# One modulation stage folded into the attention's projection, and norm and split fused ahead of two mixers

## The chip, the cores and the metric

The kernel runs on one core of a Trainium2 chip. The metric is the device time of one execution in microseconds; of three executions the median is taken.

## The reference, cut to what matters

Two blocks run one after the other on one sequence of 256 tokens with 1024 channels; the second block carries 256 context tokens beside it, so its tensors are 512 wide. All values are float32. Three parts of it are touched.

The attention of the first block ends in a projection that is added to the residual stream: `x = x + o @ w_out`.

Each layer of the second block has a modulation, made from two condition vectors (one for the context, one for the tokens) with a weight of 1024 x 6144:

```python
m = silu(cond) @ w + b                      # six parts of 1024 for each of the two
h = rmsnorm_2(x, g) * (1 + m[1]) + m[0]     # ahead of the mixer: scale and shift per channel
```

The even mixer (layer 0) multiplies h by `w_in`: 40 output tiles of 128 columns, and 32 columns more that are the raw step sizes of the state-space scan, `dt = softplus(h @ w_dt + dt_bias)`. The odd mixer (layer 1) takes the 256 tokens in column-major order of their 4 x 64 grid, multiplies h by its own `w_in`, of which the first eight weight tiles make the values, and goes on with a gated recurrence.

## The kernel before, in words

Channels lie on the 128 partitions, in KD = 8 tiles; tokens run along the free dimension: T = 256, T2 = 512, and SEGS = 2 segments (context, tokens). All large weights form one stream of tiles of 128 x 1024 floats (512 KB), which SyncE loads in order into a ring of 12 slots; a slot is refilled as soon as its consumer says so. The program is a row of blocks. In each block every engine has its own instruction list, written out by hand, and the engines meet only in semaphores; between blocks there is a barrier of all engines, but weights of the blocks behind are already in the ring.

Where float32 accuracy is kept with fast matmuls, an operand is split into a rounded part (`hi`, a cast by ScalarE) and the rest (`lo`, a subtraction by VectorE), and `product_of_parts` (L250 to L252) makes three matmuls of each pair: hi hi, hi lo, lo hi. Plain float32 matmuls (norm sums, modulation, step sizes, the attention's projection) appear as two records each.

The norm (`norm_scalar`, `norm_tensor`, `mod_norm_vector`, `mod_norm_shift`) goes: eight squares on ScalarE (L130), eight matmuls with ones on TensorE (L139), a square root on ScalarE (L132), a reciprocal on VectorE (L1209), then for each of the 16 pieces of 256 columns a scaling on VectorE (L1213, signal `made`) and a shift on ScalarE (L1228, signal `ready`).

`linear_residual` is the attention's projection: eight output tiles of eight matmuls each (L977), each in its own PSUM bank, and an addition on VectorE behind each (L985).

`modulation` is a block of its own ahead of the even mixer. ScalarE makes the SiLU of the condition (L1184), TensorE makes eight groups of four matmuls (L1139): the condition, padded to 32 columns, is the stationary operand, 512 weight columns move, and the four matmuls of a group write the four 32-row strips of one PSUM bank. Then comes a copy (L1186), four transposes (L1146), and the bias and the gains on VectorE (L1156 to L1163). This makes the first of twelve such results; with it the first two parts of layer 0 are known, which the even mixer's norm needs. The other results are made inside `even_in`, two groups behind each of the first four output tiles and one behind each of the next 32.

`even_in` makes the even mixer's product. After the norm ScalarE casts all of h (L1381), VectorE subtracts (L1480, signal `h_split`). TensorE first makes the step sizes, 32 matmuls with h as the stationary operand and 32 moving columns (L1304), then waits for all eight `h_split`, then goes through 40 output tiles in four PSUM banks. The weights are split in half tiles, three buffers deep (L1341 on ScalarE, L1443 on VectorE); the first three are split between the norm's steps: on ScalarE behind the square root, on VectorE behind the scalings. The first 16 tiles are pairs of value and gate of a convolution with 31 taps; its taps are spread over the rest of the block, half of them as scalings on ScalarE with additions on GpSimd (L1372, L1432), half on VectorE (L1471), from the sixth pair on.

`odd_mixer` begins in the same way, with the shift written to another buffer in column-major order for the token half, then the casts (L2757) and subtractions (L2856), and a wait for all eight before the first matmul of the value phase, which goes through eight steps of 24 matmuls, one weight tile each; the weight tiles are split three deep (L2749, L2843).

Of the kernel before, what the change touches and what calls it, by code (L numbers as in the profile page):

```python
# [7 lines left out]
F32 = mybir.dt.float32  # L8
# [4 lines left out]
ALU = mybir.AluOpType  # L13
# [3 lines left out]
P = 128  # L17
# [439 lines left out]
def nsa(k, x, gain_kv, gain_q, pos, rope, gate_w_in, cmp_w1_in, cmp_small_in, masks_in):  # L457
# [6 lines left out]
    first, o_slots = k.take(20), k.take(8)  # L464
# [5 lines left out]
    with local:  # L470
# [486 lines left out]
        linear_residual(k, "attn_out", o_slots, attn, KD, T, x, x_cols=slice(0, T))  # L957


def linear_residual(k, name, first, inp, kt, n, x, x_cols):  # L960

    nc = k.nc
    per = kt // TILES
    with stage_semaphores(nc, name, "product", "added") as (product, added), \
            nc.Block(name=name, no_gpsimd_drain=True) as block:

        @block.sync
        def _(sp):
            k.refill(sp, first, KD * per, product, per=per)

        @block.tensor
        def _(pe):
            for m in range(KD):
                for c in range(per):
                    w = k.slot(pe, first + m * per + c)
                    for t in range(TILES):
                        mm = pe.matmul(k.ps[:, m, 0:n], w[:, t, :], inp[:, c * TILES + t, :],  # L977
                                       start=(c + t == 0), stop=(c == per - 1 and t == TILES - 1))
                mm.then_inc(product, 1)

        @block.vector
        def _(dve):
            for m in range(KD):
                dve.wait_ge(product, m + 1)
                dve.tensor_tensor(x[:, m, x_cols], k.ps[:, m, 0:n], x[:, m, x_cols], ALU.add)  # L985

# [8 lines left out]
def out_tiles(w):  # L995

    kk, m = w.shape
    return w.reshape(kk // P, P, m // P, P).transpose(2, 1, 0, 3).reshape(m // P, P, -1, TILES * P).transpose(0, 2, 1, 3).reshape(-1, P, TILES * P)


def first_block_stream(a):
# [19 lines left out]
    out.append(out_tiles(a["w_out_b"][0].reshape(HEADS, HD, D)[PAIRED_HEADS].reshape(-1, D)))  # L1021
# [146 lines left out]
def modulation(k, cond, padded, bias, mods, weights, gains):  # L1168


    nc = k.nc
    with nc.sbuf_tensor("mod_rows", [P, MOD_RUN], F32) as rows, \
            stage_semaphores(nc, "mod", "activated", "product", "taken", "turned") as sems, \
            nc.Block(name="modulation", no_gpsimd_drain=True) as block:
        activated, product, taken, turned = sems
        first = k.take(KD * MOD_PER)

        @block.sync
        def _(sp):
            k.refill(sp, first, KD * MOD_PER, product, per=MOD_PER)  # L1180

        @block.scalar
        def _(act):
            act.activation(padded[:, :, 0:2], cond, ACT.Silu).then_inc(activated, 1)  # L1184
            act.wait_ge(product, KD)
            act.copy(rows[:, :], k.ps[:, 0, :]).then_inc(taken, 1)  # L1186

        @block.tensor
        def _(pe):
            pe.wait_ge(activated, 2)  # L1190
            for t in range(KD):
                def w(i):
                    return k.slot(pe, first + t * MOD_PER + i)[:, :, :].rearrange("p a f -> p (a f)")

                mod_product(k, pe, padded, w, 0, t).then_inc(product, 1)
            pe.wait_ge(taken, 1)
            mod_turn(k, pe, rows, 2).then_inc(turned, 1)

        @block.vector
        def _(dve):  # L1200
            dve.memset(padded[:, :, 2:], 0.0).then_inc(activated, 1)
# [1993 lines left out]
```

## Time and profile before

| | us |
|---|---|
| median of three executions | 2676.66 (2675.87 to 2685.55) |
| the profiled execution's own time | 2677.42 |
| its span in the profile | 2675.7 |
| TensorE busy | 2243.2 |
| VectorE busy | 1680.9 |
| ScalarE busy | 1344.0 |
| GpSimd busy | 289.1 |

The span runs from the first to the last recorded instruction, so the execution's own time is a little longer. Busy shares are means over stages that have different limits: a stage is read from its own timeline. A timeline row is: start, duration of the merged instructions, engine (PE is TensorE, PEld its weight loads, DVE is VectorE, ACT is ScalarE), line, operation, what it writes and reads, the shape, the count, and in brackets how long the engine sat idle before and what released it. The granted clock is a share of 2.4 GHz: 0.50 is the 1.2 GHz level.

### The profile page before, as it was taken

How to read it: one execution, taken by the hardware profiler on the slowest of the kernel's cores; microseconds unless marked ns; L12 is line 12 of the kernel's file. 1: busy time of each engine (PE TensorE's matmuls, PEld its weight loads, DVE VectorE, ACT ScalarE, POOL GpSimd, SP SyncE). 2: the span in 40 equal slices, each digit the busy share in tenths (PEclk: the TensorE clock that was granted, in tenths of full speed). 3: DMA queues.
4: the chain of work that ended last, by engine and by line, in shares of the span. 5: the costliest groups of instructions: out<-in, count | busy, mean ns of one | idle time of the engine just before them, and what ended most of it. 6: DMA issues, size and time to landing. Idle time of an engine off the chain costs nothing. (4 is left out here: it accounts for less than half of the span.)

```text
span 2675.7 us, 36524 instructions
## 1 busy us (share of the span) xinstructions
PE 2243.2 (84%) x12204; PEld 1831.6 (68%) x12204; DVE 1680.9 (63%) x2773; ACT 1344.0 (50%) x2101; POOL 289.1 (11%) x355
## 2 busy tenths in 40 slices
PE   3999789889986988886889689998398987599994
PEld 3999666679973656555757567776287775477773
DVE  4674235367523259995655369997437774489994
ACT  2663215256423245544443358786447661378883
POOL 0000000000000157552400001100000000001000
PEclk8999999999997989887999789999598898799997
DMA  5444331234434645430002169998222121399992
GB/s 195 150 164 177 113 109 51 89 121 165 173 108 157 242 176 202 175 134 9 1 32 72 55 251 391 388 387 341 87 87 72 56 72 55 122 351 393 394 395 88
DMA packets 126954, 454.78 MB, mean 170 GB/s; under 512 B 13792, under 2 KB 17504, under 8 KB 126688
## 3 DMA queue, kind: packets, MB, share of 16 engines
q1 hardware_dynamic: 115872, 413.14, 41.3%
q0 software_dynamic: 10944, 39.85, 3.9%
q8 instruction: 80, 1.31, 0.2%
q14 instruction: 58, 0.48, 0.1%
HBM read 431.97 MB, written 20.97 MB: 169 GB/s over the span
## 5 line engine op out<-in xcount | busy, mean ns | idle before, releaser
L2340 DVE TENSOR_TENSOR moe_w_lo<-ring,moe_w_hi 128x1024 fp32r<-128x1024 f32 x384 | 462.6, 1221 | 62.5 <-ACT moe_w_hi L2278 57.5
L2278 ACT CAST moe_w_hi<-ring 128x1024 fp32r<-128x1024 f32 x384 | 399.0, 1049 | 148.0 <-PE ps L252 120.7
L250 PE MATMUL ps<-ffn_h_hi,ffn_w_hi 128*128 128x256 f32 x704 | 205.2, 291 | 33.0 <-DVE ffn_h_lo L369 17.3
L250 PE MATMUL ps<-moe_w_hi,moe_own 128*128 128x512 f32 x512 | 214.3, 419 | 12.1 <-DVE moe_own L2347 11.1
L251 PE MATMUL ps<-moe_w_lo,moe_own 128*128 128x512 f32 x512 | 205.2, 401 | 0.0
L252 PE MATMUL ps<-moe_w_hi,moe_own 128*128 128x512 f32 x512 | 205.1, 400 | 0.0
L251 PE MATMUL ps<-ffn_h_lo,ffn_w_hi 128*128 128x256 f32 x704 | 201.9, 287 | 0.0
L252 PE MATMUL ps<-ffn_h_hi,ffn_w_lo 128*128 128x256 f32 x704 | 201.7, 286 | 0.0
L359 DVE TENSOR_TENSOR ffn_w_lo<-ring,ffn_w_hi 128x1024 fp32r<-128x1024 f32 x132 | 155.3, 1218 | 69.9 <-ACT ffn_w_hi L326 69.9
L326 ACT CAST ffn_w_hi<-ring 128x1024 fp32r<-128x1024 f32 x132 | 131.3, 1046 | 126.6 <-PE ps L252 70.5
L250 PE MATMUL ps<-even_h_hi,even_w_hi 128*128 128x512 f32 x320 | 141.1, 441 | 44.1 <-DVE even_w_lo L1443 43.9
L250 PEld LDWEIGHTS ps<-ffn_h_hi,ffn_w_hi 128*128 128x128 f32 x704 | 137.7, 196 | 40.0 <-issue 39.8
L1432 POOL TENSOR_TENSOR h<-rstd,h 128x241 f32<-128x241 f32 (+14 forms) x120 | 88.7, 760 | 648.2 <-ACT rstd L1372 640.2
L2190 POOL DMA_INDIRECT moe_got<-token_rows,moe_idx x32 | 44.6, 1393 | 919.0 <-DVE moe_idx L2335 919.0
L1471 DVE SCALAR_TENSOR_TENSOR h<-sq,cols,h 128x241 f32<-128x241 f32 (+14 forms) x240 | 138.8, 638 | 4.9
L251 PEld LDWEIGHTS ps<-ffn_h_lo,ffn_w_hi 128*128 128x128 f32 x704 | 138.0, 196 | 0.0
L252 PEld LDWEIGHTS ps<-ffn_h_hi,ffn_w_lo 128*128 128x128 f32 x704 | 137.8, 196 | 0.0
L251 PE MATMUL ps<-even_h_lo,even_w_hi 128*128 128x512 f32 x320 | 133.2, 416 | 0.0
L252 PE MATMUL ps<-even_h_hi,even_w_lo 128*128 128x512 f32 x320 | 133.1, 416 | 0.0
L250 PEld LDWEIGHTS ps<-moe_w_hi,moe_own 128*128 128x128 f32 x512 | 98.3, 192 | 44.9 <-DVE moe_own L2347 14.9
L250 PEld LDWEIGHTS ps<-even_h_hi,even_w_hi 128*128 128x128 f32 x320 | 65.3, 204 | 92.1 <-DVE even_w_lo L1443 54.7
L1443 DVE TENSOR_TENSOR even_w_lo<-ring,even_w_hi 128x512 fp32r<-128x512 f32 x80 | 68.0, 883 | 75.0 <-ACT even_w_hi L1341 73.2
(455 smaller groups left out, 5497.7 us busy)
## 6 DMA issues: line engine op xcount, KB each, us to landing
ring<-in_weights SPq DMA_DIRECT2D x766, 512.0 KB, 5.3
expert_rows<-moe_y POOLq DMA_DIRECT2D x32, 512.0 KB, 7.0
token_rows<-moe_token_rows SPq DMA_DIRECT2D x6, 512.0 KB, 2.6
sq<-in_cmp_w SPq DMA_DIRECT2D x1, 2048.0 KB
both<-in_x SPq DMA_DIRECT2D x1, 1024.0 KB, 5.8
both<-in_context SPq DMA_DIRECT2D x1, 1024.0 KB, 8.1
out<-both SPq DMA_DIRECT2D x1, 1024.0 KB, 4.8
cols<-in_cols SPq DMA_DIRECT2D x1, 720.5 KB, 9.2
```

Of the source, the lines that this page charges most:

```text
L250: pe.matmul(out, w_hi, x_hi, start=start, stop=False)
L251: pe.matmul(out, w_hi, x_lo, start=False, stop=False)
L252: return pe.matmul(out, w_lo, x_hi, start=False, stop=stop)
L326: act.copy(w_hi[:, j % WB, half], w).then_inc(w_rounded, 1)
L359: tt = dve.tensor_tensor(w_lo[:, j % WB, half], k.ring[:, (first + 2 * j + half) % RING], w_hi[:, j % WB, half], ALU.subtract)
L1432: pool.tensor_tensor(o, of, o, ALU.add)
L1443: dve.tensor_tensor(w_lo[:, g % WB], k.ring[:, at_slot[n] % RING, half * HALF:(half + 1) * HALF, :], w_hi[:, g % WB], ALU.subtract).then_i ...
L1471: dve.scalar_tensor_tensor(o, i, ftaps[:, m, j:j + 1], o, ALU.mult, ALU.add)
L2190: pool.indirect_dma_start(out=got[:, s, :], out_offset=None, in_=rows_hbm, in_offset=bass.IndirectOffsetOnAxis(ap=idx[:, s:s + 1], axis=0) ...
L2278: act.copy(w_hi[:, j % WB].rearrange("p h f -> p (h f)"), k.slot(act, first + GU + j, e).rearrange("p a f -> p (a f)")).then_inc(w_rounded, 1)
L2340: dve.tensor_tensor(w_lo[:, j % WB].rearrange("p h f -> p (h f)"), k.ring[:, (first + GU + j) % RING].rearrange("p a f -> p (a f)"), w_hi[ ...
```

## The change

- The block `modulation` is gone. Its SiLU, 32 matmuls, copy, transposes and additions are in `linear_residual`, behind each of the eight output tiles' matmuls; the padded condition and the rows have small buffers of their own there, the output tiles take six banks in turn, and two banks are the modulation's. Its 16 weight tiles are moved in the stream between the projection's. The SiLU is made again in `even_in` for the later groups, behind the casts of h.
- Ahead of both mixers the norm no longer writes a shifted h. VectorE writes h without its shift; ScalarE adds the shift while it rounds (`mod_norm_high`), and VectorE makes (h + shift) - hi in one instruction (`mod_norm_split`), tile by tile, one tile behind the scalings. The column-major order of the odd mixer is made by these two writes. TensorE waits for one tile of h at a time in the first step, not for all eight.
- The first three weight splits stand between the squares and the square root on ScalarE, and ahead of the reciprocal on VectorE.
- The step sizes are made ahead of the third output tile as 32 rows with the 512 tokens moving (8 matmuls), the shift's part by 8 matmuls with 2 moving columns; VectorE adds it, and ahead of the seventh output tile four transposes bring the rows to the old layout.

The diff, cut to its core:

```diff
 def linear_residual(...):
+            for m in range(KD):
+                for i in range(PER):                      # PER = 1 + MOD_PER = 3 weight tiles
+                    at = first + m * PER + i
+                    if i < 2:
+                        sp.wait_ge(mod_used if i else product, m + 1)
+                    sp.dma_start(k.ring[:, at % RING], k.weights[at + RING]).then_inc(k.landed[at % RING], 16)
...
+            act.activation(padded[:, :, 0:2], cond, ACT.Silu).then_inc(mod_ready, 1)
+            act.wait_ge(mod_used, KD)
+            act.copy(rows[:, :], k.ps[:, MOD_BANK, :]).then_inc(mod_taken, 1)
...
             for m in range(KD):
+                if m >= BANKS:
+                    pe.wait_ge(added, m - BANKS + 1)
+                w = k.slot(pe, first + m * PER)
+                for t in range(TILES):
+                    mm = pe.matmul(k.ps[:, m % BANKS, 0:n], w[:, t, :], inp[:, t, :], start=(t == 0), stop=(t == TILES - 1))
                 mm.then_inc(product, 1)
+                if m == 0:
+                    pe.wait_ge(mod_ready, 2)
...
+                mod_product(k, pe, padded, parts, MOD_BANK, m).then_inc(mod_used, 1)
+            pe.wait_ge(mod_taken, 1)
+            mod_turn(k, pe, rows, TURN_BANK).then_inc(mod_turned, 1)
...
-def modulation(k, cond, padded, bias, mods, weights, gains):
...
+def mod_norm_root(k, act, norm, x, meanwhile):
+    for t in range(KD):
+        act.activation(k.sq[:, t, :], x[:, t, :], ACT.Square).then_inc(norm[0], 1)
+    meanwhile()
+    act.wait_ge(norm[1], 1)
+    act.activation(k.root[:, :], k.ps[:, NORM_BANK, :], ACT.Sqrt, scale=1.0 / D, bias=k.eps[:, 0:1]).then_inc(norm[2], 1)
+
+def mod_norm_high(k, act, shift, made, h_hi, rounded, by_column=False):
+    for t in range(KD):
+        for j in range(SEGS):
+            act.wait_ge(made, t * SEGS + j + 1)
+            act.activation(segment(h_hi, t, j, by_column), token_order(k, t, j, by_column), ACT.Identity,
+                           bias=shift[:, t, j:j + 1]).then_inc(rounded, 1)
+
+def mod_norm_split(k, dve, norm, x, gain, shift, made, rounded, h_hi, h_lo, h_split, by_column=False):
+    dve.wait_ge(norm[2], 1)
+    dve.reciprocal(k.rstd[:, :], k.root[:, :])
+    dve.drain()
+    for t in range(KD + 1):
+        if t < KD:
+            for j in range(SEGS):
+                own = slice(j * T, (j + 1) * T)
+                dve.scalar_tensor_tensor(k.h[:, t, own], x[:, t, own], gain[:, t, j:j + 1], k.rstd[:, own],
+                                         ALU.mult, ALU.mult).then_inc(made, 1)
+        if t:
+            for j in range(SEGS):
+                dve.wait_ge(rounded, (t - 1) * SEGS + j + 1)
+                last = dve.scalar_tensor_tensor(segment(h_lo, t - 1, j, by_column), token_order(k, t - 1, j, by_column),
+                                                shift[:, t - 1, j:j + 1], segment(h_hi, t - 1, j, by_column), ALU.add, ALU.subtract)
+            last.then_inc(h_split, 1)
...
 even_in, TensorE:
-                pe.wait_ge(ready, KD * SEGS)
-                for tt in range(TT):
+                def step_sizes():
                     for t in range(KD):
-                        mm = pe.matmul(k.ps[:, 6, tt * 32:(tt + 1) * 32], k.h[:, t, tt * P:(tt + 1) * P], dt_w[:, t, :],
-                                       start=(t == 0), stop=(t == KD - 1))
-                mm.then_inc(dt_product, 1)
-                pe.wait_ge(h_split, KD)
+                        pe.matmul(k.ps[0:32, 6, :], dt_w[:, t, :], k.h[:, t, :], start=(t == 0), stop=(t == KD - 1))
+                    for t in range(KD):
+                        mm = pe.matmul(k.ps[0:32, 5, 0:SEGS], dt_w[:, t, :], shift[:, t, :], start=(t == 0), stop=(t == KD - 1))
+                    mm.then_inc(dt_across, 1)
...
                 for n in range(NM):
+                    if n == 2:
+                        step_sizes()
+                    if n == 6:
+                        turn_sizes()
...
+                            if n == 0:
+                                pe.wait_ge(h_split, t + 1)
...
 even_in, ScalarE:
+                mod_norm_root(k, act, norm, x, first_splits)
+                mod_norm_high(k, act, shift, made, h_hi, rounded)
+                act.activation(padded[:, :, 0:2], cond, ACT.Silu).then_inc(mod_ready, 1)
...
 odd_mixer, TensorE:
-                    pe.wait_ge(h_split, KD)
                     for t in range(KD):
+                        pe.wait_ge(h_split, t + 1)
...
 odd_mixer, VectorE:
-                    mod_norm_vector(k, dve, norm, x, (0, 1), gain, T2, made)
                     for n in range(WB):
                         split(n)
...
+                    mod_norm_split(k, dve, norm, x, gain, shift, made, rounded, h_hi, h_lo, h_split, by_column=True)
```

## Rows read from the trace of the kernel before

**Rows 1.** The page, part 1: busy time, share of span, instructions.

```profile
PE 2243.2 (84%) x12204; PEld 1831.6 (68%) x12204; DVE 1680.9 (63%) x2773; ACT 1344.0 (50%) x2101; POOL 289.1 (11%) x355
```

**Rows 2.** Timeline, 823 to 839 us: the modulation's block (start, duration, engine, line).

```profile
823.21 1.28 ACT L1184 ACT_TABLE_LOAD   x1 [5.83 <-PEq L51]
824.77 9.63 PE L1139 MATMUL ps<-ring,xbc 128*32 128x512 f32 x60 [7.91 <-ACT xbc L1184]
...
834.82 1.05 PE L1139 MATMUL ps<-ring,xbc 128*32 128x512 f32 x4 [0.42 <-DMA ring<-in_weights]
...
837.96 0.18 DVE L1163 TENSOR_TENSOR gains<-gains,cols 128x16 f32<-128x16 f32 x1
838.85 4.26 ACT L130 ACTIVATE sq<-both 128x512 f32<-128x512 f32 x8 [2.35 <-PEq L51]
```

**Rows 3.** Timeline, 498 to 528 us: the attention's projection.

```profile
498.95 27.86 PE L977 MATMUL ps<-qn,ring 128*128 128x256 f32 x128 [1.48 <-PEq L51]
...
526.85 0.42 DVE L985 TENSOR_TENSOR both<-ps,both 128x256 f32<-128x256 f32 x1 [3.03 <-PE ps L977]
```

**Rows 4.** Timeline, 848 to 883 us: head of the even mixer.

```profile
848.40 0.69 ACT L132 ACTIVATE root<-ps,eps 128x512 f32<-128x512 f32 x1 [3.99 <-PE ps L139]
...
852.55 6.42 DVE L1213 SCALAR_TENSOR_TENSOR h<-both,gains,rstd 128x256 f32<-128x256 f32 x16
853.07 6.49 ACT L1228 ACTIVATE h<-h,mods 128x256 f32<-128x256 f32 x16 [2.44 <-DVE h L1213]
858.89 1.89 DVE L1443 TENSOR_TENSOR even_w_lo<-ring,even_w_hi 128x512 fp32r<-128x512 f32 x3
...
859.62 13.86 PE L1304 MATMUL ps<-cols,h 128*128 128x32 f32 x64 [11.25 <-ACT h L1228]
...
860.70 4.90 DVE L1480 TENSOR_TENSOR even_h_lo<-h,even_h_hi 128x512 fp32r<-128x512 f32 x8
...
873.29 0.77 PE L250 MATMUL ps<-even_h_hi,even_w_hi 128*128 128x512 f32 x1
...
881.04 1.92 PE L1139 MATMUL ps<-ring,xbc 128*32 128x512 f32 x16
```

**Rows 5.** Windows: length, busy (instructions) by engine, granted clock, DMA share, GB/s.

```profile
499.00:527.00 28.00, 27.81 (x128) 24.15 (x128) 3.12 (x8) 0.00 (x0) 0.00 (x0) 1.00 0.38 132
859.00:873.20 14.20, 13.59 (x64) 13.59 (x64) 6.60 (x11) 4.82 (x10) 0.00 (x0) 0.50 0.12 38
882.00:900.00 18.00, 18.00 (x101) 11.36 (x94) 3.96 (x6) 4.37 (x6) 0.00 (x0) 1.00 0.87 319
900.00:940.00 40.00, 40.00 (x200) 27.11 (x199) 9.44 (x17) 16.20 (x26) 12.55 (x20) 1.00 0.76 277
1020.00:1060.00 40.00, 39.22 (x181) 26.01 (x180) 39.18 (x55) 22.64 (x39) 30.92 (x40) 0.94 0.56 208
```

**Rows 6.** Timeline, 1902 to 1941 us: head of the odd mixer.

```profile
1902.82 4.26 ACT L130 ACTIVATE sq<-both 128x512 f32<-128x512 f32 x8 [15.16 <-PEq L51]
...
1913.19 0.69 ACT L132 ACTIVATE root<-ps,eps 128x512 f32<-128x512 f32 x1 [4.80 <-PE ps L139]
...
1923.67 3.49 DVE L2843 TENSOR_TENSOR hg_w_lo<-ring,hg_w_hi 128x1024 fp32r<-128x1024 f32 x3
...
1932.03 0.80 PE L250 MATMUL ps<-hg_w_hi,hg_h_hi 128*128 128x512 f32 x1 [18.88 <-DVE hg_h_lo L2856]
...
1934.73 0.17 DVE L2868 TENSOR_SCALAR hg_lbs<-hg_lbs 128x8 f32<-128x8 f32 x1
...
1939.61 1.05 ACT L2749 CAST hg_w_hi<-ring 128x1024 fp32r<-128x1024 f32 x1 [8.38 <-PE ps L252]
```

**Rows 7.** Groups by line and form: count, busy us, mean ns, idle before.

```profile
L2210 PE MATMUL ps<-moe_tok,moe_onehot 128*128 128x2 f32 x96 | 14.0, 238 | 7.4 <-DVE moe_onehot L2330 7.4
L721 PE MATMUL ps<-ident,sc 128*64 128x128 f32 x16 | 3.1, 275 | 0.0
L3002 DVE SCALAR_TENSOR_TENSOR both<-ps,mods,both 128x256 f32<-128x256 f32 x8 | 3.9, 484 | 26.8 <-PE ps L2985 26.8
```

More of the change, by code:

```diff
@@ L1165, in mod_keep @@
     return last
-def modulation(k, cond, padded, bias, mods, weights, gains):
[L1171 to L1201, printed above, removed]
-            dve.wait_ge(turned, 1)
-            mod_keep(k, dve, 0, 2, bias, mods, weights, gains)
 def mod_norm_vector(k, dve, norm, x, segs, gain, n, made):
@@ L1373, in scale_taps, with first_splits @@
                         sc.then_inc(tap_scaled, 1)
-                norm_scalar(k, act, norm, x, T2)
-                for g in range(WB):
-                    split(g)
-                mod_norm_shift(k, act, (0, 1), shift, made, ready)
-                act.drain()
-                for t in range(KD):
-                    act.copy(h_hi[:, t, :], k.h[:, t, :]).then_inc(rounded, 1)
+                def first_splits():
+                    for g in range(WB):
+                        split(g)
+                mod_norm_root(k, act, norm, x, first_splits)
+                mod_norm_high(k, act, shift, made, h_hi, rounded)
+                act.activation(padded[:, :, 0:2], cond, ACT.Silu).then_inc(mod_ready, 1)
                 for m in range(KD):
@@ L2617, in odd_mixer @@
             PR, TURN, ATT, STATE, OUT = (0, 1, 2), 3, 4, (5, 6), 7
-            with stage_semaphores(nc, "odd", *NORM_SEMS, "made", "ready", "rounded", "h_split", "used", "w_rounded", "w_split",
+            with stage_semaphores(nc, "odd", *NORM_SEMS, "made", "rounded", "h_split", "used", "w_rounded", "w_split",
                                   "lb1", "lb2", "lb3", "v_made", "v_kept", "taken", "logged", "kx_made", "cum", "expd", "rels",
@@ L2749, in split, with first_splits @@
                             act.copy(w_hi[:, n % WB], k.slot(act, in_slots + n)).then_inc(w_rounded, 1)
-                    norm_scalar(k, act, norm, x, T2)
-                    for n in range(WB):
-                        split(n)
-                    mod_norm_shift(k, act, (0, 1), shift, made, ready, col_major=True)
-                    act.drain()
-                    for t in range(KD):
-                        act.copy(h_hi[:, t, :], H[:, t, :]).then_inc(rounded, 1)
+                    def first_splits():
+                        for n in range(WB):
+                            split(n)
+                    mod_norm_root(k, act, norm, x, first_splits)
+                    mod_norm_high(k, act, shift, made, h_hi, rounded, by_column=True)
                     act.wait_ge(lb1, 1)
@@ L2850, in _ @@
                     lw.then_inc(lb1, 1)
-                    mod_norm_vector(k, dve, norm, x, (0, 1), gain, T2, made)
                     for n in range(WB):
                         split(n)
-                    for t in range(KD):
-                        dve.wait_ge(rounded, t + 1)
-                        dve.tensor_tensor(h_lo[:, t, :], H[:, t, :], h_hi[:, t, :], ALU.subtract).then_inc(h_split, 1)
+                    mod_norm_split(k, dve, norm, x, gain, shift, made, rounded, h_hi, h_lo, h_split, by_column=True)
                     dve.memset(att[:, :, :, :], 0.0)
@@ L3106, in second_block @@
             padded = xbc[:, XBC - 2, 0:KD * MOD_CG].rearrange("p (t r) -> p t r", t=KD)
-            modulation(k, col("cond").rearrange("p (t s) -> p t s", s=2), padded, col("mod_b"), mods, weights, gains)
-            even_in(k, x, col, gains[:, 0, 0], part(0, 0), zs, xbc, dt, padded, col("mod_b"), mods, weights, gains)
+            even_in(k, x, col, gains[:, 0, 0], part(0, 0), zs, xbc, dt, cond, padded, bias, mods, weights, gains)
             ssd(k, col, tri, dt, zs, xbc)
```

118 lines of the change are left out of this document (77 added, 41 removed).

## The prediction

> **What bounds the kernel now.** Read first the page's busy shares [rows 1]: no engine bounds the whole program, TensorE least wrongly with 84% busy, so the change has to be priced stage by stage. Second, the timeline of the small stage that makes the first sixth of the modulation [rows 2]. The reader is to see that it runs alone: from its first instruction at 823.21 to the first square of the next stage at 838.85, 15.64 us, VectorE and ScalarE do next to nothing. Third, the timeline of the attention's output projection [rows 3]: 27.86 us of matmuls without a gap, one 0.42 us addition behind the last. Its window [rows 5] shows TensorE at a granted clock of 1.00 (the 2.4 GHz level) and DMA at 0.38 of its share. Fourth, the heads of the two mixers [rows 4, 6]. In the even mixer the root is ready at 849.09 (call it s); then come the reciprocal and 16 scalings, ScalarE's shift, the weight split, the rounding and the subtraction, each waiting for the whole of the one before. h is split at 865.60, but TensorE is in the 64 step-size records until 873.48 (0.2166 us each, at a clock of 0.50, the 1.2 GHz level [rows 5]); the first product starts at s + 24.2 and the first output tile is done when the modulation's matmuls follow it at 881.04, s + 31.95. In the odd mixer s is 1913.88 and the first product starts at 1932.03, s + 18.15, released by h_lo. Last, the windows [rows 5]: from 882 to 940 TensorE is busy all the time, so until about the tenth output tile what it gains or loses moves everything behind it. Later VectorE is (39.18 of 40.00 us), but its tap work starts from tiles that TensorE makes, so it shifts with them.
>
> **Modulation out of its own stage.** Removed: 15.64 us [rows 2]. Even_in's first square then stands where the stage's first instruction stood; the gap between blocks is the same kind before and after.
> Added to the projection: 8 groups of four matmuls in 32-column strips. In the even mixer two groups of the same form took 1.92 us [rows 4], 0.96 each, so 7.7 us, all on TensorE's path. Ends: 11.1 us, what 64 such records took in the old stage with a slow clock and DMA waits (824.77 to 835.87 [rows 2]), and 5.7, from the dense windows [rows 5]: tiles 0 to 3 carry two groups each and 40 records at 18.00 / 101, 7.1 us, later tiles one group and 32 records at 0.2, 6.4, so a group is 0.7. I take 7.7 because it is the same instruction at the same clock. The tail (copy, turn, bias) ran from 835.87 to 838.14 in the old stage: 2.27 us, now open again; the last addition (0.46 us behind the last product) goes under it. Sum 7.7 + 2.27 - 0.46 = +9.5.
> Costed at nothing: the SiLU with its table load and the memset, under the first tile's 3.5 us of products (27.86 / 8); uncovered they would be at most 1.6 us (823.21 to 824.77). The wait on the bank that tiles 6 and 7 reuse: the addition it needs is six tiles old. The DMAs: SP now issues 24 refills here instead of 8 (the 16 of the old stage are moved here, none is new), waiting in turn for product and modulation. A ring of 12 holds the first four tiles' three weights each; the fifth's are asked for from tile one's end and needed four tiles, some 17 us, later. 1.5 MB per 4.4 us is 350 GB/s, and [rows 5] show 319 sustained in 18 us with TensorE never waiting. The feed-forward stage behind has its norm to run before it needs its weights. The stage and the projection together: -15.64 + 9.5 = -6.1.
>
> **Head of the even mixer.** The squares and the sum: TensorE comes from a longer pause than before, as in the odd mixer. There the stretch from first square to root is 11.06 us [rows 6], here 10.24 [rows 2, 4]: +0.8 (ends -2, if TensorE stayed fast, and +4, if it stayed slow for all of it).
> The weight splits (1.89 us of VectorE) go into that stretch, where VectorE waits; ScalarE's three casts stand before the square root now: its 4.26 us of squares leave 6.8 of the 11.06 us [rows 6] for them and a table load (1.28 [rows 2]). If not covered, 1.9. VectorE's memset of the padding falls into the same wait.
> After s: 3.46 us to the first scaling (849.09 to 852.55), then 16 scalings and 16 subtractions of 256 columns. The scalings run at 6.42 / 16 = 0.401 each [rows 4]; the new subtraction is the same kind of instruction with another output type, so 0.401 again (ends 0.31, half of a 512-column subtraction at 4.90 / 8 = 0.61, and 0.49 [rows 7]). So 32 x 0.401 = 12.8, h is split at s + 16.3, and the last tile's three matmuls end 0.7 to 1.3 later, at either clock; 1.1 taken. First output tile at s + 17.45 instead of s + 31.95: -14.5. ScalarE's rounding (6.49 / 16 = 0.41 each [rows 4]) lies under the next two scalings (0.80), since a subtraction follows one tile behind. The SiLU behind the rounding ends at about s + 16.8, under the same tile; the table load that it needs falls where ScalarE waited for TensorE.
> The step sizes as rows: now 8 matmuls of 512 columns with 32 output rows, 8 of 2 columns, and four transposes, all in the TensorE-bound stretch. One strip group above, 512 columns wide, took 0.96, so 8 x 0.96 = 7.7. The 2-column ones: 16 records of at most 14.0 / 96 = 0.146 [rows 7], 2.3 at most; half taken, 1.2. Transposes 4 x 0.19 = 0.8 [rows 7]. Sum +9.7 (ends 7.5 and 12). VectorE's additions behind them (the row shift, then the biased logs) wait for matmuls that TensorE issued before the tile VectorE has just used, and come after it has freed the banks, so nobody waits for them.
> Even head: +0.8 - 14.5 + 9.7 = -4.0.
>
> **Head of the odd mixer.** The splits (3.49 us) go ahead of the reciprocal. The first tile of h is ready after 3.45 + 4 x 0.401 + 0.40 + 0.49 (the latent half is written with a stride; the strided row at 0.49 is [rows 7]), about s + 6.05 with the release, instead of s + 18.15: -12.1. TensorE needs 7.6 us for the first step (1932.03 to 1939.61) and VectorE makes a tile every 1.7, so only the first is waited for. Late next would be the fourth weight split: VectorE ends the norm at s + 17.0, the memsets and small operations take 2.9 (1931.97 to 1934.90), the split 1.2, so s + 21.1. TensorE wants it after that step and two dense ones (24 records, 6.4 - 0.96 = 5.4 each [rows 4, 5]), at s + 24.5. Three microseconds of cover.
>
> **Sum.** -6.1 - 4.0 - 12.1 = -22.2 us against the profiled execution's 2677.42 (span 2675.7 and 1.7 around it). That execution is 0.8 above the median of 2676.66, so the forecast in medians is 2654.5.
>
> **Rivals.**
> A, the handshake: VectorE waits for ScalarE in every tile of the split instead of running ahead. Then each tile pays a scaling and two roundings in the open, up to 0.40 + 2 x 0.41 = 1.2 us [rows 4]; 8 x 1.2 = 10 us in the even head, nothing much in the odd one: 2664.7. For it: two waits per tile where one pass ran through; against: 0.80 us of other work covers 0.49 us, and in the old head the rounding chain kept up.
> B, the odd head's start is given back, because weight splits queue behind the longer norm: 2654.5 + 12.1 = 2666.6. For it the 3 us margin; against, it would have to be missed by 15.
> C, the slower side: the clock. After the idle head TensorE starts the first tile in groups of three matmuls that each wait for VectorE, and stays at 1.2 GHz. An output tile with its groups costs the 7.1 us of above in tiles 1 to 3 and 6.4 behind, at the full clock [rows 5]; at half the clock each costs as much again, and so do the row matmuls. Tiles 1 and 2 with the 9.7 give +24 and eat the whole gain; held through tile 4 it is 7.1 x 3 + 9.7 + 6.4 = +37, 2691. For it: the stretch ahead of the first tile was at 0.50 throughout, with TensorE at work in 13.59 of its 14.20 us [rows 5]. Against: the dense products behind that were at 1.00 within one tile (882 to 900), and tile 1 here is just as dense.
> The Trainium skill speaks for C: "TensorE: Matmul & The Clock Gate", section "Loop structure matters more than you think", calls a loop with a wait ahead of each matmul the bad case, which runs at the lower clock. By that rule the first tile is slow and the tiles behind it recover; taken alone it costs the last group and a part of tile 1, as tile 0 before paid 7.75 us where 24 dense records are about 5.4 (6.4 less a group), so +2.3 and 2656.8, inside the forecast's own spread; no row of this kernel shows such a paced tile.
> D, the terms at their friendly ends (norm -2, subtractions at 0.31, row matmuls 7.5): about -9, 2646.
>
> **Numbers.** 0.5% of 2676.66 is 13.4 us, about what a measurement here tells from no change: under 2663.3 is faster, over 2690 slower. The forecast with its own spread of 2648 to 2661 has 0.72, A 0.11, B 0.06, C 0.04, D and beyond 0.07. A lies at the border and counts half: faster 0.84, same 0.12, slower 0.04. The range 2645 to 2666 leaves out C, most of B and the outer part of D.
>
> **What would show it.** After: no instructions between the final norm and the next square but a block's gap; the projection's stage about 37 us long, its matmuls without DMA waits; the first even product 6 us behind the root and the modulation's first group 17.5 behind it; eight row matmuls in the third tile at about 1 us each; the odd mixer's first product 6 us behind its root, its steps not waiting for weight splits; the taps still filling VectorE, only earlier. Wrong if a wait for h_hi stands ahead of the new subtractions (A), if TensorE waits for hg_w_lo in the value phase (B), or if the granted clock is under 1.00 in the tiles behind the first (C).

## The result, and the profile after

The changed kernel takes 2654.85 us (median of six, 2647.91 to 2658.89) against 2678.8 for the kernel before on the same chip: a ratio of 0.9906, interval 0.9887 to 0.9925. The forecast was 2654.5. The profiled execution took 2654.4 with a span of 2652.6, 23.1 us less than before. When this kernel was measured again (last experiment), one of six executions took 5527.86 us; it counts in that median and not in the ratio.

First the page's part 1. The engines' totals stand nearly where they stood [rows 1]: the time didn't come from less work.

```profile
PE 2239.4 (84%) x12176; PEld 1819.5 (69%) x12176; DVE 1689.0 (64%) x2793; ACT 1338.7 (50%) x2086; POOL 290.6 (11%) x355
```

Second, the timeline of the projection, answering to [rows 3]. Behind each 16 records of products stands a group of eight in 32-column strips; then come the copy, the turn and the gains, and at 540.30 the next block begins. Behind the first row no products and no group of TensorE have a wait in brackets.

```profile
499.94 3.69 PE L994 MATMUL ps<-qn,ring 128*128 128x256 f32 x16 [1.47 <-PEq L51]
...
503.56 1.07 PE L1174 MATMUL ps<-ring,attn_out_cond 128*32 128x512 f32 x8
...
504.55 3.72 PE L994 MATMUL ps<-qn,ring 128*128 128x256 f32 x16
508.20 1.06 PE L1174 MATMUL ps<-ring,attn_out_cond 128*32 128x512 f32 x8
...
537.22 0.59 ACT L985 COPY attn_out_rows<-ps 128x512 f32<-128x512 f32 x1 [35.81 <-PE ps L1174]
...
539.26 0.17 DVE L1198 TENSOR_TENSOR gains<-gains,cols 128x16 f32<-128x16 f32 x1
540.30 1.99 ACT L326 CAST ffn_w_hi<-ring 128x1024 fp32r<-128x1024 f32 x2 [2.50 <-PEq L291]
```

Third, the timeline of the even mixer's head, answering to [rows 4]. The root is ready at 843.39; the first product comes 6.07 behind it, the first tile's end 17.18 (860.57). VectorE's scalings and subtractions follow one another without a bracket. Ahead of the third tile's products stand the eight row matmuls (16 records, 7.03 us as they overlap) and the 2-column ones (0.64).

```profile
832.55 4.26 ACT L1241 ACTIVATE sq<-both 128x512 f32<-128x512 f32 x8 [5.85 <-PEq L51]
...
842.70 0.69 ACT L1244 ACTIVATE root<-ps,eps 128x512 f32<-128x512 f32 x1 [4.34 <-PE ps L139]
...
848.44 0.88 DVE L1268 SCALAR_TENSOR_TENSOR even_h_lo<-h,mods,even_h_hi 128x256 fp32r<-128x256 f32 x2
849.23 0.88 DVE L1263 SCALAR_TENSOR_TENSOR h<-both,gains,rstd 128x256 f32<-128x256 f32 x2
849.46 0.77 PE L250 MATMUL ps<-even_h_hi,even_w_hi 128*128 128x512 f32 x1 [6.80 <-DVE even_h_lo L1268]
...
858.87 0.50 PE L250 MATMUL ps<-even_h_hi,even_w_hi 128*128 128x512 f32 x1 [0.62 <-DVE even_h_lo L1268]
...
860.57 1.92 PE L1174 MATMUL ps<-ring,xbc 128*32 128x512 f32 x16
...
869.83 7.03 PE L1346 MATMUL ps<-h,cols 128*32 128x512 f32 x16
...
876.70 0.64 PE L1348 MATMUL ps<-mods,cols 128*32 128x2 f32 x16
877.27 0.50 PE L250 MATMUL ps<-even_h_hi,even_w_hi 128*128 128x512 f32 x1
```

Fourth, windows of the same stretch, with the columns of [rows 5]. TensorE goes through the first output tile at the pace at which VectorE hands over tiles of h, 1.58 us each; call it the paced tile. The granted clock is at the 1.2 GHz level for its first 5.3 us, and at 2.4 GHz from then on.

```profile
849.40:854.70 5.30, 5.24 (x10) 2.99 (x11) 5.30 (x14) 2.93 (x7) 0.00 (x0) 0.50 0.00 0
854.70:860.50 5.80, 4.29 (x15) 2.25 (x13) 4.91 (x13) 4.42 (x9) 0.00 (x0) 0.98 0.00 0
...
877.30:900.00 22.70, 22.70 (x118) 15.06 (x117) 5.77 (x10) 4.23 (x7) 0.00 (x0) 1.00 0.65 240
```

Fifth, the odd mixer's head, answering to [rows 6]: the root ends at 1897.46, the first product starts 6.17 behind it. The fourth and fifth weight splits are the two instructions of the row at 1918.06; the step that needs the fourth starts at 1922.90 without a wait.

```profile
1896.77 0.69 ACT L1244 ACTIVATE root<-ps,eps 128x512 f32<-128x512 f32 x1 [2.41 <-PE ps L139]
...
1903.63 0.80 PE L250 MATMUL ps<-hg_w_hi,hg_h_hi 128*128 128x512 f32 x1 [6.91 <-DVE hg_h_lo L1268]
...
1918.06 2.35 DVE L2911 TENSOR_TENSOR hg_w_lo<-ring,hg_w_hi 128x1024 fp32r<-128x1024 f32 x2
...
1922.90 0.39 PE L250 MATMUL ps<-hg_w_hi,hg_h_hi 128*128 128x512 f32 x1
```

The whole difference, by stretches between such rows of the two traces (us; "first tap" is ScalarE's first tap scaling, at 920.25 and 907.02; the "projection product" is the odd mixer's first behind its value phase, at 1979.36 and 1951.98):

| stretch | before | after | difference | forecast |
|---|---|---|---|---|
| projection: first product to next block's first instruction | 29.27 | 40.36 | +11.1 | +9.5 |
| the modulation's own block | 15.64 | 0 | -15.6 | -15.6 |
| even: first square to root | 10.24 | 10.84 | +0.6 | +0.8 |
| even: root to first tile's end | 31.95 | 17.18 | -14.8 | -14.5 |
| even: first tile's end to first tap | 39.21 | 46.45 | +7.2 | +9.7 |
| odd: first square to root | 11.06 | 11.50 | +0.4 | 0 |
| odd: root to first product | 18.15 | 6.17 | -12.0 | -12.1 |
| odd: first product to first projection product | 47.33 | 48.35 | +1.0 | 0 |
| sum of the touched stretches | | | -22.0 | -22.2 |
| all the rest of the span | | | -1.1 | 0 |

### The profile page after: what moved, and what is told of

It reads as the page before. It is cut to its first block and busy times, and to the rows that moved or that the text cites. A ratio compares the mean times of both kernels' runs of the same rounds, so it can differ in the third digit from the quotient of the medians.

```text
span 2652.6 us, 36457 instructions
## 1 busy us (share of the span) xinstructions
PE 2239.4 (84%) x12176; PEld 1819.5 (69%) x12176; DVE 1689.0 (64%) x2793; ACT 1338.7 (50%) x2086; POOL 290.6 (11%) x355
## 5 line engine op out<-in xcount | busy, mean ns | idle before, releaser
L250 PE MATMUL ps<-moe_w_hi,moe_own 128*128 128x512 f32 x512 | 214.1, 418 | 12.1 <-DVE moe_own L2417 11.1
```

The lines of the kernel that those rows point to most:

```text
L250: pe.matmul(out, w_hi, x_hi, start=start, stop=False)
```

## The experiments

The theory is that of the prediction: the gain is the removed block less what the projection takes up, and two heads that start earlier because tiles of h reach TensorE one by one. The rivals were its A (a handshake), B (the odd start given back) and C (the clock), and that the fused arithmetic alone, not the overlap, made the gain.

**The modulation alone.** The projection is that of the changed kernel; both mixers are those of before, with the SiLU kept for their later groups.

```diff
 even_in, odd_mixer (against the changed kernel)
-                mod_norm_root(k, act, norm, x, first_splits)
-                mod_norm_high(k, act, shift, made, h_hi, rounded)
+                norm_scalar(k, act, norm, x, T2)
+                for g in range(WB):
+                    split(g)
+                mod_norm_shift(k, act, (0, 1), shift, made, ready)
...
```

> The kernel before with one part of the change: the modulation's first sixth goes into the attention's projection; both mixers keep their old norm, split and step sizes. Theory 1 (the parts are independent and each pays in its own stage): the stage of 15.6 us goes, the projection is 11.1 longer as in the changed kernel, so 4.5 us faster than before, about 2674; the even mixer's first product still 24.2 us behind the root, the odd one's 18.2. Rival (the old stage also warmed TensorE and filled the ring for the even mixer, so what it costs comes back behind it): no difference to before, the even mixer's norm or first tiles longer by 4 us.

Measured: 2674.17 us (ten runs), ratio 0.9984 (0.9967 to 1.0001). The timeline shows the first product at 868.56, 24.19 behind its root of 844.37, and the odd one at 1927.31, 18.16 behind 1909.15: the old heads, to a few hundredths.

```profile
868.56 0.77 PE L250 MATMUL ps<-even_h_hi,even_w_hi 128*128 128x512 f32 x1
...
1927.31 0.80 PE L250 MATMUL ps<-hg_w_hi,hg_h_hi 128*128 128x512 f32 x1 [18.89 <-DVE hg_h_lo L2902]
```

Against 2677.64 for the kernel before in this comparison, moving the modulation is worth some 4 us (3.5 by the medians, 15.6 - 11.1 - 0.6 by the rows); the heads have the other 19. The interval just touches no change, as an effect of this size does here.

**All tiles first.** The changed kernel, but TensorE waits for all eight tiles of h before its first product, in both mixers.

```diff
-                                pe.wait_ge(h_split, t + 1)
+                                pe.wait_ge(h_split, KD)
...
-                        pe.wait_ge(h_split, t + 1)
+                        pe.wait_ge(h_split, KD)
```

> The changed kernel, but TensorE waits for all eight tiles of h ahead of the first product in both mixers. Theory 1 (the gain in the heads is overlap: products under the split): even mixer's first product at root + 16.1 instead of + 6.1 and the first tile's end at + 23.8 instead of + 17.2, so 6.6 lost; odd mixer's first product at root + 17.5 instead of + 6.2, 11.3 lost; together 18 us slower than the changed kernel, about 2673. Rival (fusing shift, rounding and subtraction is itself the gain, VectorE and ScalarE being quicker through the norm): within 3 us of the changed kernel.

Measured: 2673.57 (ten runs), ratio 0.9987 (0.9971 to 1.0004). The timeline: the first product stands 16.36 behind the root of 844.94, released by the last h_lo, and the first tile ends at 24.55.

```profile
861.30 0.77 PE L250 MATMUL ps<-even_h_hi,even_w_hi 128*128 128x512 f32 x1 [17.09 <-DVE even_h_lo L1268]
...
869.49 1.92 PE L1174 MATMUL ps<-ring,xbc 128*32 128x512 f32 x16
```

The fused norm and the early splits, without the overlap, leave the time where the modulation alone leaves it: the row matmuls' 7.2 us eat what the even head still gains (31.95 - 24.55 = 7.4), and in the odd head 17.77 stands where 18.15 stood. What the heads bring to the end of the program needs the overlap.

**Row matmuls twice.** The eight matmuls of the step sizes are made a second time.

```diff
                     if n == 2:
+                        for t in range(KD):
+                            pe.matmul(k.ps[0:32, 6, :], dt_w[:, t, :], k.h[:, t, :], start=(t == 0), stop=(t == KD - 1))
                         step_sizes()
```

> The changed kernel with the eight 512-column matmuls of the step sizes made twice. Theory 1 (the stretch is bound by TensorE, so what is put there is paid in full): the block of matmuls ahead of the third tile 7.0 us longer, everything behind it 7.0 later, 2662. Rival (VectorE's taps bound the stage, TensorE catches up while VectorE works them off): under 2 us slower.

Measured: 2659.26 (six runs), ratio 0.9935 (0.991 to 0.996). The timeline of TensorE has both sets:

```profile
870.60 7.03 PE L1360 MATMUL ps<-h,cols 128*32 128x512 f32 x16
877.47 7.03 PE L1346 MATMUL ps<-h,cols 128*32 128x512 f32 x16
```

From root to first tap 63.63 became 70.51, +6.9, and from there to the scan the two are equal (305.93 and 305.94). The term lies wholly on the path, at 0.86 us each where 0.96 was forecast.

**No lag.** Each tile's subtractions follow its own scalings, not those of the next tile, so VectorE waits for ScalarE in every tile: rival A made on purpose.

```diff
-    for t in range(KD + 1):
-        if t < KD:
...
+    for t in range(1, KD + 1):
+        if t:
             for j in range(SEGS):
-                dve.scalar_tensor_tensor(k.h[:, t, own], x[:, t, own], ...
+                dve.scalar_tensor_tensor(k.h[:, t - 1, own], x[:, t - 1, own], ...
...
-        if t:
...
```

> The changed kernel, but VectorE subtracts each tile right behind its scalings instead of one tile later, so that ScalarE's rounding lies open. Theory 1: a tile takes 1.9 to 2.0 us instead of 1.58, the even mixer's first tile ends 2.8 us later; the odd mixer's first product is 0.8 earlier; in all 2 us slower, 2657. The prediction's rival A (a scaling and two roundings in the open per tile) would be 1.2 us per tile: 10 us slower, 2664.

Measured: 2660.48 (nine runs), ratio 0.9932 (0.9912 to 0.9952). Its timeline shows VectorE's wait for ScalarE, 0.18 a tile, two groups behind the paced tile that are slower than the 1.92 us of the changed kernel, and in the value phase a wait for the fourth weight's lower part:

```profile
847.75 0.88 DVE L1267 SCALAR_TENSOR_TENSOR even_h_lo<-h,mods,even_h_hi 128x256 fp32r<-128x256 f32 x2 [0.18 <-ACT even_h_hi L1251]
...
863.26 2.79 PE L1174 MATMUL ps<-ring,xbc 128*32 128x512 f32 x16
...
1923.79 0.47 PE L250 MATMUL ps<-hg_w_hi,hg_h_hi 128*128 128x512 f32 x1 [0.84 <-DVE hg_w_lo L2910]
```

The first tile ends 20.03 behind the root instead of 17.18, as expected. Not expected was the clock, in the windows: a pace of 1.86 us a tile instead of 1.58 leaves it at 0.50 past 862 and into the last window, where the changed kernel had 0.98 from 854.7.

```profile
858.00:862.00 4.00, 3.58 (x7) 1.95 (x8) 3.27 (x8) 2.69 (x5) 0.00 (x0) 0.50 0.00 0
862.00:866.00 4.00, 4.00 (x20) 1.10 (x19) 1.39 (x2) 1.76 (x4) 0.00 (x0) 0.62 0.02 4
```

So the two groups behind the tile took 2.79 us and not 1.92, and root to first tap became 67.35, +3.7. The odd head did not come 0.8 earlier but 0.3. And there VectorE ends its norm 22.0 behind the root instead of 17.8: those 4.2 us are more than rival B's margin, and TensorE waits 0.84. So the margin is real and small.

**Splits late.** The first three weight splits go behind the square root again.

```diff
-                mod_norm_root(k, act, norm, x, first_splits)
+                mod_norm_root(k, act, norm, x, lambda: None)
+                first_splits()
                 mod_norm_high(k, act, shift, made, h_hi, rounded)
```

> The changed kernel with ScalarE's first three weight casts behind the square root again in both mixers; VectorE, whose three splits stand ahead of its reciprocal, has to wait for them. Theory 1 (the early splits are free because both engines wait for the norm's sum there): the first product moves from root + 6.1 to about + 8.4 in the even mixer and from + 6.2 to + 10.4 in the odd one, the even mixer's first tile ends 2.3 later; together 6.5 us slower than the changed kernel. Rival (they only change places with other waits): first products stay within 1 us.

Measured: 2665.18 in one run, of which 3.1 us more than in the changed kernel lie in the odd recurrence (246.1 from first to last projection product, for 243.0). The timeline of the even head: the reciprocal waits behind the subtractions, and the first product stands 8.38 behind the root of 843.42; in the odd head it is 10.51.

```profile
843.95 1.90 DVE L1501 TENSOR_TENSOR even_w_lo<-ring,even_w_hi 128x512 fp32r<-128x512 f32 x3 [11.03 <-ACT even_w_hi L1398]
...
845.77 3.35 DVE L1257 RECIPROCAL rstd<-root 128x512 f32<-128x512 f32 x1
...
851.80 0.77 PE L250 MATMUL ps<-even_h_hi,even_w_hi 128*128 128x512 f32 x1 [9.11 <-DVE even_h_lo L1268]
```

Putting the splits into the norm's wait is worth 2.3 and 4.3 us. Ahead of the root it costs nothing that shows: with the splits behind the root, from first square to root still took 10.86 in the even and 11.35 in the odd mixer here, and 10.86 in the even one with the modulation alone. So the table's +0.6 and +0.4 are not the splits'. They go with the granted clock over that stretch: 10.24 us at 0.83 and 11.06 at 0.74 before, 10.84 at 0.75 and 11.50 at 0.71 after, 11.35 at 0.72 here.

**Old odd norm, tile by tile.** The odd mixer keeps the separate shift, cast and subtraction of before, but TensorE waits for one tile at a time.

```diff
 odd_mixer (against the kernel before)
-                    pe.wait_ge(h_split, KD)
                     for t in range(KD):
+                        pe.wait_ge(h_split, t + 1)
                         pe.wait_ge(w_split, t + 1)
```

> The changed kernel with the odd mixer's old norm, shift, rounding and subtraction, but TensorE waiting for one tile of h at a time. Theory 1 (both halves are needed: the wait per tile, and a first tile that is ready early): VectorE still makes 16 scalings and three splits before the first subtraction, so the first product at root + 13.9; 7.7 us later than in the changed kernel (+ 6.2), 4.3 earlier than with the old wait (+ 18.2). Rival (the wait per tile is the whole gain): first product at about root + 6 to + 8.

Measured: 2667.16 in one run, with an odd recurrence of 249.1 (below); the timeline has the first product at 1910.58, 13.94 behind its root of 1896.64 and right behind the first subtraction.

```profile
1906.44 3.49 DVE L2913 TENSOR_TENSOR hg_w_lo<-ring,hg_w_hi 128x1024 fp32r<-128x1024 f32 x3
...
1910.58 0.80 PE L250 MATMUL ps<-hg_w_hi,hg_h_hi 128*128 128x512 f32 x1 [14.67 <-DVE hg_h_lo L2926]
```

Of the odd head's 12.0 us, the finer wait alone gives 4.2 (18.15 to 13.94); the other 7.8 need the order of work by tiles and the early splits.

**Sizes in the gaps.** Each row matmul of the step sizes goes behind the products of its tile of h, where TensorE waits.

```diff
-                    if n == 2:
-                        step_sizes()
...
                             if n == 0:
+                                step_size(t)
```

> The changed kernel with each step-size row matmul right behind the first output tile's three products of the same tile of h, where TensorE waits for VectorE, and the shift's matmuls behind that tile. Theory 1 (what is put into the paced first tile is partly free): the first tile ends about 4 us later, the third begins 7 us less late behind it, so the first tap 3 us earlier than in the changed kernel: 2652. Rival (the clock stays low longer, since the row matmuls take twice as long there): no gain, up to 3 us slower.

Measured: 2653.82 (four runs), ratio 0.9903 (0.987 to 0.9936). A miss: root to first tap is 63.03 against 63.63, a gain of 0.6 and not 3. The timeline says why: at this pace a tile's products and its row matmul take 1.87 us (859.92 to 861.79), more than VectorE's 1.58, so TensorE sets the pace from the second tile on, and the tile ends at 866.41, 23.4 behind the root. Three dense products are 0.68 of the 1.87; the row matmul between them costs the other 1.19, and not the 0.86 of one among its like.

```profile
859.92 1.05 PE L1345 MATMUL ps<-h,cols 128*32 128x512 f32 x2
...
861.79 1.04 PE L1345 MATMUL ps<-h,cols 128*32 128x512 f32 x2
...
866.41 0.61 PE L1349 MATMUL ps<-mods,cols 128*32 128x2 f32 x15
```

**The odd head kept warm.** Fourteen extra matmuls of the first split weight tile by itself, their result unused, stand where TensorE waits for h.

```diff
+                    pe.wait_ge(w_split, 1)
+                    for _ in range(14):
+                        pe.matmul(k.ps[:, 0, :], w_hi[:, 0, 0, :], ..., start=True, stop=True)
                     for t in range(KD):
```

> The changed kernel with 14 extra matmuls of weights with weights in the odd mixer, between the norm's sum and the first product, in a bank that the first product overwrites. Theory 1 (after the idle head the first products run at the lower clock: 5.7 us of them in the changed kernel): the value phase begins at the higher clock and is 2.8 us shorter, 45.6 us instead of 48.4 from first product to first projection, 2652. Rival C of the prediction in its mild form says the same and adds nothing beyond that; a theory by which the slow start hides under VectorE's pace says no difference.

Measured: 2651.22 (four runs), ratio 0.9907 (0.9875 to 0.994). By the windows the idea failed: the extra matmuls ran at the full clock, TensorE then waited 3.7 us, and the first 6.0 us of products were at 0.50 all the same. The value phase took 48.4, as in the changed kernel.

```profile
1896.80:1900.90 4.10, 4.10 (x17) 2.70 (x15) 2.44 (x1) 0.69 (x1) 0.00 (x0) 1.00 0.63 238
1900.90:1904.60 3.70, 0.00 (x1) 0.00 (x1) 3.63 (x8) 2.08 (x4) 0.00 (x0) 0.90 0.00 0
1904.60:1910.60 6.00, 6.00 (x14) 4.74 (x15) 6.00 (x14) 3.78 (x7) 0.00 (x0) 0.50 0.00 0
```

**Gaps and pairs.** The kernel with the sizes in the gaps, and the projection's groups in pairs behind every second tile.

```diff
-                if m == 0:
+                if m == 1:
                     pe.wait_ge(mod_ready, 2)
+                for g in (m - 1, m) if m % 2 else ():
...
-                mod_product(k, pe, padded, parts, MOD_BANK, m).then_inc(mod_used, 1)
+                    mod_product(k, pe, padded, parts, MOD_BANK, g).then_inc(mod_used, 1)
```

> The changed kernel with two edits: the eight groups of the projection go in pairs behind every second output tile, so TensorE changes between full-width products and 32-column strips four times instead of eight; and the row matmuls of the step sizes stand between the products of the first even tile. In the changed kernel a single group lengthens its tile by 1.20 us, while two groups together in the even mixer took 1.85 from their start to the next product; so a group would be 0.65 and the change of kind 0.55. Theory 1 (the change of kind is what made the projection dearer than forecast): from the first product to the first square of the next stage 40.36 - 4 x 0.55 = 38.2 us. Theory 2 (a group has its own price of 1.2 here, its weights' landing or its length): 40.3 as before. The row matmuls between the products gave 0.6 between root and first tap when they were moved alone; again 0.6. Together 2654.85 - 2.8 = 2652 by theory 1, 2654 by theory 2; the trace has to tell, not the median.

Measured: 2648.05 (six runs, 2643.66 to 2661.79), ratio 0.9901 (0.9874 to 0.9927). The timeline of the projection:

```profile
499.45 7.14 PE L994 MATMUL ps<-qn,ring 128*128 128x256 f32 x32 [1.47 <-PEq L51]
...
506.52 1.92 PE L1174 MATMUL ps<-ring,attn_out_cond 128*32 128x512 f32 x16
...
515.48 1.92 PE L1174 MATMUL ps<-ring,attn_out_cond 128*32 128x512 f32 x16
...
538.47 1.99 ACT L326 CAST ffn_w_hi<-ring 128x1024 fp32r<-128x1024 f32 x2 [2.50 <-PEq L291]
```

Two tiles and a pair take 8.96 us (506.52 to 515.48), two tiles with a group each took 9.29 (twice 4.645, as 503.56 to 508.20 above). The projection is 39.02 long, 1.34 less: the change of kind and back costs some 0.33 us and not 0.55, and a group itself 0.86. Theory 1 holds with a smaller price; the 0.55 came from a pair taken from its own start to the next product, which leaves out some 0.2 us by which the products on either side grow longer. This is the lowest median measured, but of the 3.9 us between it and the changed kernel in the same comparison (2651.96, next) its rows show 1.6, 1.34 here and 0.3 ahead of the first tap (63.33), and the even norm took 0.65 of that back (11.49 from first square to root, at a granted clock of 0.71); the rest lies in code that is the same.

**The changed kernel again.**

> The changed kernel once more, unaltered, for a second profiled execution. In the executions profiled so far the odd mixer's stretch from the first projection product to the last one lay between 238.7 and 249.1 us with the same instructions, and its granted clock between 0.87 and 0.93. Theory 1 (the clock granted in this stretch differs from execution to execution and is not the change's doing): the heads repeat to 0.1 us (first even product 6.07 behind its root, first odd one 6.17, 63.6 from root to first tap), while the stretch, 243.0 in the first profile, comes out elsewhere between 238 and 250 and longer where its clock is lower. Theory 2 (each kernel has its own length of it, by how its work falls): 243.0 again within 0.5. Median 2654.85, give or take 3, faster than the kernel before by 0.8 to 1.1%.

Measured: 2651.96, ratio 0.9904 (0.9881 to 0.9927). The heads repeat: first even product 6.07 behind the root, root to first tap 63.64, first odd product 6.18. The stretch of the odd mixer from first to last projection product took 240.4 where it had taken 243.0. Windows of just this stretch, of the changed kernel's first profile, of this one, and of the kernels with the old odd norm and with the warm odd head:

```profile
1952.00:2195.00 243.00, 214.68 (x1349) 192.50 (x1350) 175.18 (x358) 157.49 (x235) 0.00 (x0) 0.90 0.20 66
```

```profile
1951.20:2191.60 240.40, 210.94 (x1349) 188.75 (x1350) 175.01 (x357) 157.41 (x235) 0.00 (x0) 0.92 0.20 66
```

```profile
1958.50:2207.60 249.10, 219.95 (x1350) 197.81 (x1351) 175.17 (x357) 157.64 (x235) 0.00 (x0) 0.88 0.19 64
```

```profile
1953.00:2191.70 238.70, 209.53 (x1349) 187.34 (x1350) 174.95 (x358) 157.28 (x235) 0.00 (x0) 0.93 0.20 67
```

The same 1349 or 1350 records of TensorE, the same busy time of VectorE and ScalarE, and a length that goes with the granted clock: 249.1 at 0.88, 238.7 at 0.93. Theory 1 holds: one kernel's stretch took 243.0 and 240.4 in two executions. What grants the clock there was not tried.

## Why the prediction was right

It was right as a whole and in its parts, and the near hit of the median (0.35 us) owes something to terms that cancelled: the touched stretches give -22.0 for -22.2, with errors of +1.6 (projection), -2.5 (step sizes) and +1.4 (the odd mixer's norm and value phase) among them. In what follows s is the end of the root, as in the prediction.

**Modulation out of its own stage.** The step held: the block went in full, TensorE waited for no weight in the projection, and the tail was 2.29 us (537.14, the last group's end, to 539.43) for 2.27. Mis-sized was the group: "In the even mixer two groups of the same form took 1.92 us [rows 4], 0.96 each". From a pair one cannot read a single: each group now stands alone between full-width products, a tile with its group takes 4.65 us and not 3.48 + 0.96, and the pairs of the experiment before the last show why: 0.33 us go into the change of kind. The Trainium skill says as much: "TensorEngine Tiling (Array Packing)", section "Key Properties", has TensorE drain when the tiling mode changes. The trace fits it, with that 0.33 us for the way there and back; it shows the time and not the drain itself.

**Head of the even mixer.** First tile's end at s + 17.18 for s + 17.45, by the steps named: 0.88 us for two scalings or two subtractions as they overlap, tiles 1.58 apart, the last three matmuls behind. The norm's +0.6 came for the reason forecast, a lower clock behind a longer pause. The step sizes were forecast at +9.7. Of that the row matmuls and the 2-column ones, 8.9 in the forecast, cost 7.2: 0.86 each for 0.96, and 0.64 us together for 1.2. The four transposes, 0.8 in the forecast, took 0.36 (905.71 to 906.07) and stand behind the products that the first tap waits for, so outside this stretch.

**Head of the odd mixer.** s + 6.17 for s + 6.05, and rival B's margin came out at 3.6 us (the fourth split done at 1919.3, half way through its row of two, and wanted at 1922.90) for the 3 forecast. There is some luck in it: the split was done at s + 21.8 for s + 21.1, and wanted at s + 25.4 for s + 24.5. Missed was the clock: the first products ran at 0.50 for 6.0 us where before it had been 3.9. Windows before and after:

```profile
1932.00:1935.90 3.90, 3.87 (x9) 3.10 (x10) 2.34 (x7) 0.00 (x0) 0.00 (x0) 0.50 0.00 0
```

```profile
1903.60:1909.60 6.00, 5.97 (x14) 4.77 (x15) 6.00 (x14) 3.74 (x7) 0.00 (x0) 0.50 0.00 0
```

That is the value phase's +1.0: half of the 2.1 us more at half the clock. The other kernels bear it out. With 3.9 us of products at 0.50 the phase took 47.3 (before, and the modulation alone); with 4.4, 47.6 (all tiles first); with 5.0, 47.9 (splits late, old odd norm); with some 5.7 to 6.1, 48.2 to 48.4 (every kernel with the new head as it is).

**Rivals.** A did not come: no bracket ahead of the subtractions; its price where it was made on purpose, 0.28 a tile (0.18 of it waiting) and 2.85 to the first tile's end, was far under the 10 us forecast, but it brings C's mild form with it. B did not come. C came for 5.3 us of the first tile and hid under VectorE's pace there; from 854.7 the clock was up, though three tiles' products still waited 0.33 to 0.62 us for VectorE. The rule weighed in the prediction (the Trainium skill, "TensorE: Matmul & The Clock Gate", section "Loop structure matters more than you think") has a long DMA wait between every matmul as its bad case; the waits here are for VectorE and under 0.7 us. Even so part of the paced tile was slow in the changed kernel, and all of it without the lag, where the strips behind ran at the low clock too. The +2.3 us did not arise: tile 1 was at 1.00. Two prices of the rivals were added up wrongly, without effect on the forecast: A's 2654.5 + 10 is 2664.5, and the three terms named for D give some 6.5 us, not 9.

**The rest.** -1.1 us lies in code that was hardly touched or not at all, as a sum of pieces of both signs between the rows of the table: +1.0 ahead of the projection, -2.7 from there to the even mixer, -3.6 from the first tap to the odd mixer, +4.3 behind the value phase. One is seen: between the last VectorE instruction of the block ahead of the odd mixer and its first square 6.0 us passed before and 2.6 after. With one part of the change or another it was 5.8 in two kernels and 2.6 in the others, so it isn't tied to an edit here; its cause stays open. That the other pieces are of the kind that the last experiment shows, the granted clock in the long recurrences, is likely and not shown.

## What to carry to other kernels

When a chain of whole passes (scale, shift, round, subtract) feeds a matrix engine, the gain lies in handing over tile by tile, in the order in which the consumer reads: here the fused arithmetic without the finer wait brought only what the moved step sizes cost, and the finer wait without the new order a third of the odd head's gain. Small matmuls of another shape are cheapest side by side; price a single one with the change of kind there and back, not as half of a pair. Fill idle time with work only where it doesn't become the pace: a gap of 0.6 us per tile could not hide a matmul that costs 1.19 there.

## What the runs showed of the hardware

- The pace of a loop that waits changed how long the low clock lasted, by far more than the pace itself: with tiles 1.58 us apart TensorE was at the 2.4 GHz level 5.3 us after its first product (3.1 with the splits late); with 1.86 it was still at 1.2 GHz after 13 (848.78 to 862). With the sizes in the gaps, where TensorE has work in place of the waits, it was up after 5.5 (849.1 to 854.6) at much the same pace.
- Fourteen matmuls at full clock, ended 3.7 us ahead of the work, did not spare it the low clock: 0.50 for 6.0 us, as without them.
- One program's executions differ by some 20 us (the kernel before: 2666.84 to 2688.82 in twenty-six runs). The odd mixer's recurrence alone, the same code in every kernel here, took from 238.7 to 249.1 with its granted clock in the windows above. A change of under 5 us is read from the rows of its stretch, not from medians.
